# Adaptive-norm bias rows added by VectorE from two staging buffers instead of by a TensorE matmul

## The chip, the cores and the metric

The kernel runs on all 8 cores of one Trainium2 chip, without traffic between them: each core takes 16 sample tokens and 64 of the 512 prompt tokens. A core has TensorE (PE, matmuls), VectorE (DVE), ScalarE (ACT), GpSimd (POOL) and SyncE (SP), each with an instruction stream of its own, and 16 DMA engines. The metric is the device time in microseconds of the slowest core; the median of several executions is given.

## The reference

One layer of a streaming encoder. What the change touches is the first line of `_adaln`; its six parts scale, shift and gate what follows.

```python
def _adaln(c, w_ada, b_ada):
    h = jax.nn.silu(c) @ w_ada + b_ada          # (1, 2048) @ (2048, 12288) + (12288,)
    return jnp.split(h[:, None, :], 6, axis=-1)
...
    sh1, sc1, g1, sh2, sc2, g2 = _adaln(c, w_ada, b_ada)
    xm = _rmsnorm(x, norm_mix) * (1 + sc1) + sh1
    fq, fk, fv, logf, bq, bk, bv, ga, gb = _mixer_inputs(xm, w_in, b_forget)
    ya, fox_state = fox_fn(fq, fk, fv, logf)
    yb, band_state = band_fn(bq, bk, bv)
    merged = jax.nn.sigmoid(ga) * (ya @ w_branch_fox) + jax.nn.sigmoid(gb) * (yb @ w_branch_band)
    x = x + g1 * (merged @ w_out)
    xf = _rmsnorm(x, norm_ffn) * (1 + sc2) + sh2
    x = x + g2 * _peer(xf, w_query, sub_keys, expert_u, expert_v)
```

## The kernel before

The work has three stages. **First**, to about 190 us: the input norm, the first 8 of the 24 blocks of 512 columns of `silu(c) @ w_ada` (shift and scale of the mixer), and the first keys and values. **Second**, to about 851 us: the rest of the mixer's projections (`kv` tiles, `wide` tiles for queries and gates), both attentions, and 14 more blocks of the adaptive norm, numbers 8 to 21. **Third**: branch products, `w_out`, the norm, the query product, VectorE's search for the top keys, the last two blocks 22 and 23, then the gathers of expert rows from memory, first `expert_u`, then `expert_v`.

All large weights come through one ring of 8 buffers of 512 KB (`weight_raw`), loaded by SP in one fixed order; a load waits until the buffer eight tiles back is free. A "whole" tile (adaptive norm, caches) goes to PE as it is. A "split" tile (`kv`, `wide`) is first rounded by ACT to a high half (line 172), from which POOL or DVE takes the low half (line 183); three pairs of these halves rotate.

One block of the adaptive norm is 8 tiles of two chunks each. For each of the 16 chunks PE multiplies the 32-column condition (two columns of it are used) with 512 weight columns (line 238), and puts the product into one quarter of a PSUM bank: `q` picks partitions 0, 32, 64 or 96. After the fourth chunk stands the bias matmul (line 233): a row of `ident` picks the block's row out of `b_late`, 16 rows of 512 columns, and adds it into the first quarter; from there on the quarters are shifted by one. DVE copies the bank out (`copy`, line 250), PE adds the quarters and spreads the two rows over the 80 tokens (`turn`, line 261), and DVE takes the result (`keep`): blocks 8 to 21 go to the staging buffer `ada_staged` (line 280), from which ACT's queue stores them to memory (`store`, line 287), to be loaded into `ada_rows` in the third stage (line 1121); blocks 22 and 23 go into `ada_rows` directly (line 276).

The order of the second stage is written out once, in `mix_schedule`: a list of steps that every engine walks through. `some_ada(3)` or `some_ada(4)` puts three or four tiles of the adaptive norm between other work, first the stores that have come due, then the turns, then the tiles. So a block's turn stands behind its last tile by one such call, and its store by two. At every step ACT first rounds the split tiles that have come due and then does the step's own part; DVE first takes the low halves. An engine's stream is in order: what waits holds all behind it, on ACT the DMA issues as well as the roundings.

Of the kernel before, what the change touches and what calls it, by code (L numbers as in the profile page):

```python
# [23 lines left out]
D = 2048  # L24
# [186 lines left out]
class Ada:  # L211
# [3 lines left out]
    def __init__(self, c, ws, k):  # L215
# [4 lines left out]
        self.staged = c.sb("ada_staged", [OWN, WIDE])  # L220
        self.dram = c.nc.dram_tensor("ada_tokens", [ADA_BLOCKS - ADA_FIRST, OWN, WIDE], F32, kind="Internal").ap()
        self.rows_ready, self.cond_ready = c.sem("ada_rows_ready"), c.sem("cond_ready")
        self.stored = c.sem("ada_stored")

    def multiply_tile(self, pe, n, i):
# [4 lines left out]
        if i == 2 and n >= ADA_FIRST:  # L230
            m = n - ADA_FIRST
            pick = self.k["ident"][0:ADA_BLOCKS - ADA_FIRST, m:m + 1].broadcast_to([ADA_BLOCKS - ADA_FIRST, QUAD])
            pe.matmul(bank[0:QUAD, :], pick, self.k["b_late"][:], start=False, stop=False, skip_group_check=True)
        w = self.ws.next_whole(pe)
        for kk in range(KPT):
            chunk = i * KPT + kk
            q = (chunk + (n >= ADA_FIRST and chunk >= 4)) % 4
            mm = pe.matmul(bank[q * QUAD:(q + 1) * QUAD, :], self.cond_act[:, chunk, :], w[:, kk * WIDE:(kk + 1) * WIDE],  # L238
                           start=(chunk < 4), stop=(chunk >= DC - 4), skip_group_check=True)
# [25 lines left out]
    def keep(self, dve, n):  # L265
# [7 lines left out]
        else:  # L273
            m = n - ADA_FIRST
            if n >= ADA_LATE:
                dve.tensor_copy(self.late[:, m * WIDE:(m + 1) * WIDE], a[0:OWN, :]).then_inc(c.out_read, 1)
                return
            if m:
                dve.wait_ge(self.stored, 16 * m)
            op = dve.tensor_copy(self.staged[:], a[0:OWN, :])  # L280
        op.then_inc(c.out_read, 1)

    def store(self, act, n, read):

        m = n - ADA_FIRST
        act.wait_ge(self.c.out_read, read)
        act.dma_start(self.dram[m], self.staged[:]).then_inc(self.stored, 16)
# [189 lines left out]
def mix_stage(c, inp, ws, ada, k, y_t, gate_rows, proj, logf_out):  # L477
# [4 lines left out]
    with ExitStack() as tmp:  # L482
# [64 lines left out]
        with nc.Block() as block:  # L547
# [238 lines left out]
            def _(act):  # L786
# [16 lines left out]
                for step in steps:  # L803
# [45 lines left out]
                    elif name == "gate_store":  # L849
                        act.wait_ge(wide_read, QUERIES + step[1] + 1)  # L850
                        act.dma_start(gate_rows[step[1]], staged[:]).then_inc(gate_stored, 16)
                    elif name == "ada_store":
# [9 lines left out]
                act.wait_ge(ada.stored, 16 * (ADA_LATE - ADA_FIRST))  # L862
# [194 lines left out]
def final_stage(c, inp, ws, ada, k, y_t, gate_rows, x_own, idx_t, gate_t, x_norm, ada_rows, y_out):  # L1057

    nc = c.nc
    with ExitStack() as tmp:  # L1060
# [50 lines left out]
        with nc.Block() as block:  # L1111
            @block.sync
            def _(sp):
# [12 lines left out]
                sp.dma_start(gain, inp["norm_ffn"].broadcast_to([OWN, D])).then_inc(small_in, 16)  # L1126
                ws.load(sp, out)
# [376 lines left out]
LATER = ("ident", "add_heads", "add_tokens", "b_late", "b_forget", "mask", "pick_heads", "head_rows", "new_mask", "iota", "ungroup")  # L1504
# [70 lines left out]
def shared_layout(a):  # L1575
# [26 lines left out]
    for t in range(OWN):  # L1602
# [7 lines left out]
        "b_late": np.ascontiguousarray(b_ada[2 * D:].reshape(-1, WIDE)),  # L1610
# [73 lines left out]
```

## Time and profile before

| | us |
|---|---|
| Median of 3 runs | 1579.28 (1579.22 to 1595.87) |
| Profiled execution | 1586.06 |
| Its span on the slowest core (core 6) | 1584.3 |
| Spans of the eight cores | 1553.6 to 1584.3 |
| PE busy | 1410.5 (89%) |
| DVE busy | 575.3 (36%) |
| ACT busy | 267.5 (17%) |
| POOL busy | 323.2 (20%) |

The profile is of one execution; all of its times in this document are of core 6, counted from the start of its span, where no other core is named. Busy shares are means over stages that have different limits, so a stage is read by itself. The granted clock is the share of full speed at which PE ran.

### The profile page before, as it was taken

The numbers are of one execution on the slowest core, as the hardware profiler recorded it, in microseconds if no ns is written. First come the engines' busy times: TensorE is split into PE (matmuls) and PEld (weight loads), VectorE is DVE, ScalarE is ACT, GpSimd is POOL, SyncE is SP. The second block draws the span as 40 slices with busy tenths as digits, with TensorE's granted clock in tenths as the row PEclk, the third lists the DMA queues.
The fourth block names the chain that finished last, engine by engine and source line by source line (L and its number), as shares of the span: only waits on it lengthen the run. The fifth ranks groups of instructions, "written<-read, shape, count | busy, mean of one in ns | idle before, by whom it ended". The sixth has DMA issues, their size and how long they took to land. (4 is left out here: it accounts for less than half of the span.)

```text
span 1584.3 us, 16931 instructions; the slowest of 8 cores (1553.6 to 1584.3 us)
## 1 busy us (share of the span) xinstructions
PE 1410.5 (89%) x7088; PEld 843.1 (53%) x7088; DVE 575.3 (36%) x939; ACT 267.5 (17%) x366; POOL 323.2 (20%) x240
## 2 busy tenths in 40 slices
PE   6899998999999989999979978986667667999997
PEld 4377762687777767688844323734444442222221
DVE  3244544222333322132343113696777773000002
ACT  2122333222222212122222001111111110000000
POOL 0233110122222212132201000003323322223320
PEclk9799987788999989999989999999999999999998
DMA  9999688567677775776579997889999999999995
GB/s 289 326 287 288 194 252 254 168 213 241 215 238 242 240 252 194 237 238 208 204 243 309 328 300 271 275 265 333 343 330 345 337 338 341 332 343 338 340 334 200
DMA packets 103004, 436.64 MB, mean 276 GB/s; under 512 B 15896, under 2 KB 16160, under 8 KB 81440
## 3 DMA queue, kind: packets, MB, share of 16 engines
q1 hardware_dynamic: 71136, 259.36, 50.3%
q0 software_dynamic: 23040, 167.78, 30.9%
q10 hardware_dynamic: 8752, 8.42, 1.8%
q8 instruction: 56, 0.92, 0.2%
q14 instruction: 20, 0.16, 0.0%
HBM read 429.94 MB, written 5.57 MB: 275 GB/s over the span
## 5 line engine op out<-in xcount | busy, mean ns | idle before, releaser
L183 POOL TENSOR_TENSOR weight_lo<-weight_raw,weight_hi 128x1024 fp32r<-128x1024 f32 x64 | 155.3, 2436 | 534.5 <-ACT weight_hi L172 534.4
L172 ACT ACTIVATE weight_hi<-weight_raw 128x1024 fp32r<-128x1024 f32 x160 | 169.3, 1059 | 544.0 <-PE psum L324 233.9
L1244 PE MATMUL psum<-expert_rows,group_weights 128*32 128x512 f32 x640 | 245.4, 598 | 5.7 <-DVE group_weights L1457 5.4
L1446 DVE CUSTOM_DVE_ANT_0 expert_rows<-expert_rows,psum 128x2048 f32<-128x2048 f32 x80 | 183.1, 2288 | 67.2 <-DMA expert_rows<-in_expert_u,expert_index 65.9
L1234 PE MATMUL psum<-token_hi,pick_token 128*128 128x512 f32 x320 | 135.0, 422 | 77.5 <-DVE hidden L1446 76.7
L183 DVE TENSOR_TENSOR weight_lo<-weight_raw,weight_hi 128x1024 fp32r<-128x1024 f32 x96 | 122.1, 1276 | 141.5 <-ACT weight_hi L172 141.5
L324 PE MATMUL psum<-xm_hi,weight_hi 128*128 128x264 f32 x768 | 163.0, 295 | 2.4 <-DVE value_or_pad L1041 1.2
L1244 PEld LDWEIGHTS psum<-expert_rows,group_weights 128*32 128x32 f32 x640 | 63.5, 110 | 187.2 <-issue 150.1
L324 PE MATMUL psum<-xm_lo,weight_hi 128*128 128x264 f32 x768 | 160.6, 292 | 0.0
L324 PE MATMUL psum<-xm_hi,weight_lo 128*128 128x264 f32 x768 | 160.4, 291 | 0.0
L238 PE MATMUL psum<-weight_raw,const_cond 128*32 128x512 f32 x768 | 139.1, 662 | 13.9 <-DMA weight_raw<-in_w_ada 13.9
L1498 POOL DMA_INDIRECT expert_rows<-in_expert_u,expert_index x80 | 75.1, 939 | 370.6 <-DVE expert_index L1432 206.8
L324 PEld LDWEIGHTS psum<-xm_hi,weight_hi 128*128 128x128 f32 x768 | 124.3, 197 | 7.5 <-issue 5.3
L1235 PE MATMUL psum<-token_lo,pick_token 128*128 128x512 f32 x320 | 126.5, 395 | 0.0
L1234 PEld LDWEIGHTS psum<-token_hi,pick_token 128*128 128x128 f32 x320 | 60.7, 190 | 122.7 <-DVE hidden L1446 109.5
L324 PEld LDWEIGHTS psum<-xm_lo,weight_hi 128*128 128x128 f32 x768 | 123.8, 196 | 0.0
L324 PEld LDWEIGHTS psum<-xm_hi,weight_lo 128*128 128x128 f32 x768 | 123.6, 197 | 0.0
L1498 POOL DMA_INDIRECT expert_rows<-in_expert_v,expert_index x80 | 74.9, 937 | 174.6 <-PE psum L1244 157.7
L1462 DVE COPY weight_raw<-psum 128x512 f32<-128x512 f32 x4 | 2.5, 685 | 245.9 <-PE psum L1244 245.9
L295 PE MATMUL psum<-weight_hi,xm_hi 128*80 128x512 f32 x192 | 81.4, 424 | 11.0 <-DVE weight_lo L183 7.1
L296 PE MATMUL psum<-weight_lo,xm_hi 128*80 128x512 f32 x192 | 78.5, 409 | 0.0
L297 PE MATMUL psum<-weight_hi,xm_lo 128*80 128x512 f32 x192 | 78.3, 408 | 0.0
(237 smaller groups left out, 1380.2 us busy)
## 6 DMA issues: line engine op xcount, KB each, us to landing
weight_raw<-in_w_ada SPq DMA_DIRECT2D x192, 512.0 KB, 7.8
weight_raw<-in_w_wide SPq DMA_DIRECT2D x96, 512.0 KB, 7.7
weight_raw<-in_w_kv SPq DMA_DIRECT2D x48, 512.0 KB, 6.3
weight_raw<-in_w_branch SPq DMA_DIRECT2D x32, 512.0 KB, 9.0
weight_raw<-in_w_out SPq DMA_DIRECT2D x32, 512.0 KB, 7.8
weight_raw<-in_w_peer_query SPq DMA_DIRECT2D x32, 512.0 KB, 5.0
weight_raw<-in_w_kv_first SPq DMA_DIRECT2D x16, 512.0 KB, 9.1
x_features<-in_x_features SPq DMA_DIRECT2D x4, 1056.0 KB, 12.5
```

Of the source, the lines that this page charges most:

```text
L172: act.activation(self.hi[j % SPLIT][:], self.raw[:, n % RAW], ACT.Copy).then_inc(self.rounded, 1)
L183: eng.tensor_tensor(self.lo[j % SPLIT][:], self.raw[:, n % RAW], self.hi[j % SPLIT][:].bitcast(F32), ALU.subtract).then_inc(self.divided[w ...
L238: mm = pe.matmul(bank[q * QUAD:(q + 1) * QUAD, :], self.cond_act[:, chunk, :], w[:, kk * WIDE:(kk + 1) * WIDE], start=(chunk < 4), stop=(c ...
L295: pe.matmul(out, x_hi(chunk), w_hi[:, at], start=(chunk == 0), stop=False, skip_group_check=True)
L296: pe.matmul(out, x_hi(chunk), w_lo[:, at], start=False, stop=False, skip_group_check=True)
L297: mm = pe.matmul(out, x_lo(chunk), w_hi[:, at], start=False, stop=(chunk == tiles * KPT - 1), skip_group_check=True)
L324: mm = pe.matmul(out[h][:, 0:HALF], w[:, at], x[:, chunk, h * HALF:(h + 1) * HALF], start=(chunk == 0 and j == 0), stop=(chunk == DC - 1 a ...
L1234: pe.matmul(out, one, x_hi[:, at], start=True, stop=False)
L1235: mm = pe.matmul(out, one, x_lo[:, at], start=False, stop=True)
L1244: mm = pe.matmul(c.bank(n)[g * QUAD:(g + 1) * QUAD, :], wide_w[:, t, :], rows[:, i % RING, n * WIDE:(n + 1) * WIDE], start=(t < GROUPS), s ...
L1446: dve.tensor_tensor_reduce(out=rows[:, t % RING, :], in0=rows[:, t % RING, :], in1=c.bank(4 * (t % 2), 4), scale=1.0, scalar=0.0, op0=ALU. ...
L1498: pool.indirect_dma_start(out=rows[:, i % RING, :], out_offset=None, in_=table, in_offset=bass.IndirectOffsetOnAxis(ap=idx_t[:, t:t + 1], ...
```

## The change

The bias matmul is gone, and with it the constant `b_late` in SBUF and the shift of the quarters: chunk `i` goes to quarter `i % 4`. The staging buffer becomes two, used in turn. At the first tile of a block in the second stage, ACT's queue brings the block's 512 bias values into one of them, repeated on 80 partitions (`load_bias`), once the store of the block before the last has landed; DVE then adds the turned product to them in place, and ACT's queue stores the sum as before. Each buffer has a semaphore for the load and one for the store. For the two late blocks one load, on SP's queue behind `norm_ffn`, brings 1024 bias values on 80 partitions into `ada_rows`, where DVE adds in place.

```diff
@@ class Ada
-        self.staged = c.sb("ada_staged", [OWN, WIDE])
+        self.staged = [c.sb(f"ada_staged{b}", [OWN, WIDE]) for b in range(2)]
...
-        self.stored = c.sem("ada_stored")
+        self.stored = [c.sem(f"ada_stored{b}") for b in range(2)]
+        self.bias_in = [c.sem(f"ada_bias_in{b}") for b in range(2)]
+        self.late_bias_in = c.sem("ada_late_bias_in")
@@ def multiply_tile
-        if i == 2 and n >= ADA_FIRST:
-            m = n - ADA_FIRST
-            pick = self.k["ident"][0:ADA_BLOCKS - ADA_FIRST, m:m + 1].broadcast_to([ADA_BLOCKS - ADA_FIRST, QUAD])
-            pe.matmul(bank[0:QUAD, :], pick, self.k["b_late"][:], start=False, stop=False, skip_group_check=True)
...
-            q = (chunk + (n >= ADA_FIRST and chunk >= 4)) % 4
+            q = chunk % 4
@@ def keep
-            if n >= ADA_LATE:
-                dve.tensor_copy(self.late[:, m * WIDE:(m + 1) * WIDE], a[0:OWN, :]).then_inc(c.out_read, 1)
-                return
-            if m:
-                dve.wait_ge(self.stored, 16 * m)
-            op = dve.tensor_copy(self.staged[:], a[0:OWN, :])
+            rows = self.late[:, m * WIDE:(m + 1) * WIDE] if n >= ADA_LATE else self.staged[m % 2][:]
+            if n < ADA_LATE:
+                dve.wait_ge(self.bias_in[m % 2], 16 * (m // 2 + 1))
+            else:
+                dve.wait_ge(self.late_bias_in, 16)
+            op = dve.tensor_tensor(rows, a[0:OWN, :], rows, ALU.add)
         op.then_inc(c.out_read, 1)
+
+    def load_bias(self, act, n, bias):
+
+        m = n - ADA_FIRST
+        if m >= 2:
+            act.wait_ge(self.stored[m % 2], 16 * (m // 2))
+        act.dma_start(self.staged[m % 2][:], bias[:, m * WIDE:(m + 1) * WIDE].broadcast_to([OWN, WIDE])).then_inc(self.bias_in[m % 2], 16)
 
     def store(self, act, n, read):
...
-        act.dma_start(self.dram[m], self.staged[:]).then_inc(self.stored, 16)
+        act.dma_start(self.dram[m], self.staged[m % 2][:]).then_inc(self.stored[m % 2], 16)
@@ mix_stage, scalar
+                    elif name == "ada" and step[1] >= ADA_FIRST and step[2] == 0:
+                        ada.load_bias(act, step[1], inp["b_late"])
@@ final_stage, sync
                 sp.dma_start(gain, inp["norm_ffn"].broadcast_to([OWN, D])).then_inc(small_in, 16)
+                sp.dma_start(ada_rows[:, early * WIDE:], inp["b_late"][:, early * WIDE:].broadcast_to(
+                    [OWN, (ADA_BLOCKS - ADA_LATE) * WIDE])).then_inc(ada.late_bias_in, 16)
                 ws.load(sp, out)
```

On PE, in the middle of the second stage (a call with the first four tiles of block 15; `const_cond` is the condition, `const_b_late` the bias), the stream before has

```order
L238 MATMUL psum<-weight_raw,const_cond 32x512 [waits weight_loaded5]
L238 MATMUL psum<-weight_raw,const_cond 32x512
L233 MATMUL psum<-const_b_late,const_ident 32x512
L238 MATMUL psum<-weight_raw,const_cond 32x512 [waits weight_loaded6]
L238 MATMUL psum<-weight_raw,const_cond 32x512
```

and now

```order
L236 MATMUL psum<-weight_raw,const_cond 32x512 [waits weight_loaded5]
L236 MATMUL psum<-weight_raw,const_cond 32x512
L236 MATMUL psum<-weight_raw,const_cond 32x512 [waits weight_loaded6]
L236 MATMUL psum<-weight_raw,const_cond 32x512
L236 MATMUL psum<-weight_raw,const_cond 32x512 [waits weight_loaded7]
```

so the bias matmul between the second tile and the third is gone and nothing else has moved.

On ACT at the end of the second stage (the last two blocks, 20 and 21; the first store is block 20's, the second block 21's), before:

```order
L172 ACTIVATE weight_hi1<-weight_raw 128x1024 [waits weight_split_used,weight_loaded1]
L172 ACTIVATE weight_hi2<-weight_raw 128x1024 [waits weight_split_used,weight_loaded2]
L834 DMA out_kv<-kv_pair 128x4x80 [waits out_read]
L172 ACTIVATE weight_hi0<-weight_raw 128x1024 [waits weight_split_used,weight_loaded6]
L287 DMA ada_tokens<-ada_staged 80x512 [waits out_read]
L838 ACTIVATE prob,stat<-prob,stat 128x512 [waits maxed]
L848 DMA cum_or_v_bias<-in_sample_bias 128x528
L287 DMA ada_tokens<-ada_staged 80x512 [waits out_read]
```

and now:

```order
L172 ACTIVATE weight_hi1<-weight_raw 128x1024 [waits weight_split_used,weight_loaded1]
L286 DMA ada_staged1<-in_b_late 80x512 [waits ada_stored1]
L172 ACTIVATE weight_hi2<-weight_raw 128x1024 [waits weight_split_used,weight_loaded2]
L839 DMA out_kv<-kv_pair 128x4x80 [waits out_read]
L172 ACTIVATE weight_hi0<-weight_raw 128x1024 [waits weight_split_used,weight_loaded6]
L292 DMA ada_tokens<-ada_staged0 80x512 [waits out_read]
L843 ACTIVATE prob,stat<-prob,stat 128x512 [waits maxed]
L853 DMA cum_or_v_bias<-in_sample_bias 128x528
L292 DMA ada_tokens<-ada_staged1 80x512 [waits out_read]
```

The load of block 21's bias has come in two roundings ahead of block 20's store; the stores stand where they stood. On DVE at the same place the sequence is the same, with L280's copy, which waited for `ada_stored` and `out_ready`, now an addition that waits for `ada_bias_in1` and `out_ready`.

On SP in the third stage the late load stands ahead of the last 24 tiles of `w_out`:

```order
L160 DMA weight_raw<-in_w_out 128x1024 [waits weight_whole_used] x8
L1129 DMA ada_rows<-ada_tokens 80x10x512
L1134 DMA expert_rows<-in_norm_ffn 80x2048
L1135 DMA ada_rows<-in_b_late 80x1024
L160 DMA weight_raw<-in_w_out 128x1024 [waits weight_whole_used] x24
```

Before, the same rows stood there without the one that reads `in_b_late`.

## Rows read from the trace of the kernel before

**Rows 1.** The page: share of the DMA engines in tenths, 40 slices.

```profile
DMA  9999688567677775776579997889999999999995
```

**Rows 2.** Stretches: length, busy us (records) by engine, clock, DMA share, GB/s.

```profile
300.00:800.00 500.00, 486.63 (x3324) 378.50 (x3323) 143.82 (x223) 118.31 (x121) 110.60 (x46) 0.95 0.66 220
800.00:855.00 55.00, 42.15 (x248) 22.33 (x248) 24.72 (x36) 14.27 (x16) 1.73 (x1) 0.91 0.84 282
885.00:985.00 100.00, 85.52 (x219) 31.60 (x218) 22.74 (x37) 5.00 (x10) 0.00 (x0) 0.95 0.95 306
```

**Rows 3.** PE's waits from 300 to 800 us: total, times, longest.

```profile
PE psum L771 <- DMA weight_raw<-in_fox_v: 3.2, 2, 2.9
```

**Rows 4.** The tile const_b_late: duration in ns, min/median/max.

```profile
L233 PE MATMUL psum<-const_b_late,const_ident x32: 587/611/1057, 191.1 to 1055.5; 16*32 16x512 f32 x32
```

**Rows 5.** Timeline of PE, block 14: start, us, operation.

```profile
441.79 1.06 PE L238 MATMUL psum<-weight_raw,const_cond 128*32 128x512 f32 x8
442.79 1.04 PE L233 MATMUL psum<-const_b_late,const_ident 16*32 16x512 f32 x2
443.75 1.07 PE L238 MATMUL psum<-weight_raw,const_cond 128*32 128x512 f32 x8
```

**Rows 6.** The same of block 9.

```profile
244.50 1.24 PE L233 MATMUL psum<-const_b_late,const_ident 16*32 16x512 f32 x2
245.66 1.26 PE L238 MATMUL psum<-weight_raw,const_cond 128*32 128x512 f32 x8
```

**Rows 7.** The tile ada_staged: durations in ns, its idle time, its landings.

```profile
L280 DVE COPY ada_staged<-psum x14: 679/687/689, 243.4 to 817.9; 80x512 f32<-80x512 f32 x14
L287 ACTq DMA_DIRECT2D ada_tokens<-ada_staged x14: 310/320/442, 251.9 to 820.4; - x14
...
  DMA ada_tokens<-ada_staged: 8.4, 1
...
DMA to landing us min/median/max: 1.9/2.7/7.8
```

**Rows 8.** Timeline of DVE, end of the second stage.

```profile
817.94 0.69 DVE L280 COPY ada_staged<-psum 80x512 f32<-80x512 f32 x1 [8.35 <-DMA ada_tokens<-ada_staged]
...
821.44 2.35 DVE L183 TENSOR_TENSOR weight_lo<-weight_raw,weight_hi 128x1024 fp32r<-128x1024 f32 x2
```

**Rows 9.** Timeline of ACT, same place.

```profile
799.89 1.06 ACT L172 ACTIVATE weight_hi<-weight_raw 128x1024 fp32r<-128x1024 f32 x1 [3.59 <-DMA weight_raw<-in_w_wide]
...
811.62 1.06 ACT L172 ACTIVATE weight_hi<-weight_raw 128x1024 fp32r<-128x1024 f32 x1 [10.67 <-DMA weight_raw<-in_w_wide]
811.62 0.31 ACTq L287 DMA_DIRECT2D ada_tokens<-ada_staged  x1
```

**Rows 10.** Timeline of PE, same place.

```profile
807.79 1.05 PE L238 MATMUL psum<-weight_raw,const_cond 128*32 128x512 f32 x4 [0.60 <-DMA weight_raw<-in_w_ada]
...
811.73 0.47 PE L295 MATMUL psum<-weight_hi,xm_hi 128*80 128x512 f32 x1
...
814.54 1.03 PE L678 MATMUL psum<-const_ident,kv_pair 128*128 128x128 f32 x8
822.71 0.72 PE L295 MATMUL psum<-weight_hi,xm_hi 128*80 128x512 f32 x1 [7.13 <-DVE weight_lo L183]
...
827.92 0.60 PE L687 MATMUL psum<-const_ident,prob 128*128 128x128 f32 x4
```

**Rows 11.** The tile ada_rows: an operation of DVE on PSUM and SBUF.

```profile
L1337 DVE TENSOR_TENSOR expert_rows<-psum,ada_rows x4: 686/686/687, 932.3 to 976.7; 80x512 f32<-80x512 f32 x4
```

**Rows 12.** PE's waits, 750 to 870 us: core 3, then core 7.

```profile
PE psum L295 <- DVE weight_lo L183: 3.8, 1, 3.8
...
PE psum L295 <- DVE weight_lo L183: 7.3, 1, 7.3
```

**Rows 13.** The chain that ended last, in order of time: start, us.

```profile
914.19 19.12 DMA weight_raw<-in_w_out
```

**Rows 14.** DMA from 917 to 920 us.

```profile
DMA packets 324, 0.68 MB, mean 227 GB/s; under 512 B 5, under 2 KB 5, under 8 KB 324
```

More of the change, by code:

```diff
@@ L861, in _ @@
                 act.wait_ge(gate_stored, 16 * 2 * NBLK)
-                act.wait_ge(ada.stored, 16 * (ADA_LATE - ADA_FIRST))
+                for b in range(2):
+                    act.wait_ge(ada.stored[b], 16 * (ADA_LATE - ADA_FIRST) // 2)
                 act.wait_ge(logf_stored, 16)
@@ L1503 @@
 FIRST = (("ones", P), ("add_features", 2), ("b_first", 2 * DC), ("norm_mix", DC))
-LATER = ("ident", "add_heads", "add_tokens", "b_late", "b_forget", "mask", "pick_heads", "head_rows", "new_mask", "iota", "ungroup")
+LATER = ("ident", "add_heads", "add_tokens", "b_forget", "mask", "pick_heads", "head_rows", "new_mask", "iota", "ungroup")
 CONSTS = ("cond", "first") + LATER
@@ L1609, in shared_layout @@
                                  feature_major(a["norm_mix"][0])], axis=1),
-        "b_late": np.ascontiguousarray(b_ada[2 * D:].reshape(-1, WIDE)),
+        "b_late": np.ascontiguousarray(b_ada[2 * D:][None]),
         "norm_ffn": a["norm_ffn"][0][None], "norm_final": a["norm_final"][None],
```

## The prediction

> **What bounds the kernel now.** I read the line of DMA shares over the 40 slices first: nine tenths in the first stage (slices 0 to 3), five to eight tenths in slices 4 to 20 (160 to 830 us, the second stage), nearly always nine from slice 27 on [rows 1]. The table of stretches adds PE: from 300 to 800 us PE is busy for 486.6 of 500 us with the DMA engines at 0.66, and between 885 and 985 us the DMA share is 0.95 [rows 2]. The list of PE's waits then shows how little PE waits inside the second stage: its largest entry over 500 us is 3.2 us [rows 3]. So in the second stage time is PE's instruction stream, and an instruction taken out of it moves all that follows; in the stretch after 885 us the transfers count.
>
> **The bias matmuls.** The tile's own view gives 32 records of about 611 ns for 16 matmuls: a float32 matmul leaves two records, one behind the other [rows 4]. What one costs is read from starts in the timeline: four matmuls of the block (8 records) start at 441.79, the bias at 442.79, the next four at 443.75 [rows 5]. Four ordinary matmuls of 32 columns, each on its own quarter, share one slot of 1.0 us; the bias takes a slot of 0.96 us alone. At a lower granted clock the same slot reads 1.16 us (244.50 to 245.66) [rows 6].
>
> The page "TensorE: Matmul & The Clock Gate" of the Trainium skill, on packing small matmuls, says matmuls on different tiles of the array run concurrently; by that a bias would be a quarter of a slot, and all fourteen an estimated 3.4 us. 
>
> Could the slots close up differently without the bias? The new order keeps the quarters 0,1,2,3 for each set of four chunks, so a call of two tiles is one slot, of three or four tiles two, before and after; every bias is one slot less and nothing else. Fourteen of the sixteen stand in the second stage. On this core I read ten at 0.97, three at 1.16 and one at 1.84 us (half clock): 15.0 us. From one I expect nothing: in the last call PE already waits for the last tile of w_ada (807.79, idle 0.60) [rows 10], and that tile's buffer comes free no earlier. So 14.1 us here, 13 x 0.97 = 12.6 us on a core at full clock. The two late ones run beside VectorE's search for the top keys, which is what the end waits for there: 0.
>
> **VectorE.** Its 14 copies of 80x512 out of PSUM take 687 ns [rows 7]; they and the two late ones become additions of PSUM and an SBUF tile; the nearest row is L1337, of the same shape and operands, 686 ns [rows 11]. Nothing.
>
> **The wait that goes.** One copy waits 8.4 us for the store of the block before, since both use the one buffer [rows 7]: at 817.94, after 8.35 us idle, with the score softmax and the split of the next weight tile (L183, 821.44) queued behind it on VectorE [rows 8]. The store was issued late because on ScalarE it stood behind a rounding that waited 10.67 us for w_wide; both start at 811.62 [rows 9], and the copy went on 6.3 us later. PE waits 7.13 us for that L183, until 822.71 [rows 10]. With two buffers block 13 needs no store of block 12. What is late next? The bias of block 13 is loaded on ScalarE ahead of the rounding of 799.89, which had been waiting for 3.59 us [rows 9], so it is issued near 796.3, 14 us before the addition can start at 810.8; stores of that size land in 1.9 to 7.8 us [rows 7]. VectorE then runs the mask addition and the softmax from 811.4, held only by the scores' end at 811.8, and needs from softmax to L183 the 2.2 us that it needs now: L183 near 814.5, PE's start near 815.8, against 815.6 where its queue ends. Of the 7.1 us some 6.7 go. Also, behind that idle time PE's clock is at its half level: twelve matmuls need 5.21 us (822.71 to 827.92), and 2.81 us just before (811.73 to 814.54) [rows 10]. If the idle time goes the 2.4 us go with it: 9.1 us on this core. On the others the same wait is 3.8 to 7.3 us [rows 12], median 6.4. The bounds are 3.5 us (the shortest, no clock given back) and 9.7 us (the longest, with it).
>
> **What is added.** (a) Fourteen loads of 160 KB, 2.3 MB, in 2 KB rows. At the stage's 220 GB/s [rows 2] they are 10 us of transfer, with a third of the DMA time free and PE reading tiles that were issued eight ahead; I take 0.5 us for collisions at the few places where PE waits for tiles, with 0 and 10 as the bounds. "Trainium Kernel Development and Optimization" of the Trainium skill, under its key constraints, says that DMAs from all queues share the same 16 engines and that another issuing engine saves only issue time; ScalarE's queue therefore buys the loads no bandwidth, and what hides them is the share of 0.66. (b) Fourteen issues on ScalarE; the issues of the stores, of the same kind, take 0.31 to 0.44 us [rows 7] and run beside ScalarE's own work. Bounds 0 and 6.2 us; ScalarE mostly waits for PE, so 0.5. (c) The load of the two late rows, 320 KB, on SyncE's queue between norm_ffn and the ninth tile of w_out. That tile is what the end waits for: issued at 914.19, 19.12 us [rows 13]. The transfers ahead of it run at 227 GB/s [rows 14], the whole stretch at 306 [rows 2], so 320 KB put in front of it add 1.1 to 1.4 us; I take 1.2. (d) The 32 KB of b_late and one issue less at the start: 0.
>
> **The sum.** 14.1 + 9.1 - 0.5 - 0.5 - 1.2 = 21.0 us off the profiled execution's 1586.06, which has 1.8 us around its span of 1584.3: 1565. The median of the runs is 1579.28, 0.4% less; a core at full clock gains 12.6 + 6.4 + about 2 - 2.2 = 18.8. The two give 20: **1559.5 us**, 1.25% faster.
>
> **Rivals.** (1) The tail's wait is replaced. The same stretch has ScalarE waiting twice for w_wide; if PE is held there as long by the next weight tile, only the matmuls pay: 12.6 - 2.2 = 10.4, 1569. For it: from 800 to 855 us the DMA share is 0.84 [rows 2]. Against: the tile PE waits for had been rounded from 811.62 on, before the wait began [rows 9]. (2) The second stage is fed by DMA after all, and the loads' 10 us appear as waits of PE for tiles: 1569.5. PE's waits of at most 3.2 us [rows 3] speak against it. Both end within 1%. (3) The bias shares its slot as each ordinary matmul does, and the slot stays with the others when it goes: a quarter of 0.97, fourteen times, is 3.4 us in place of 12.6, so 9.2 us less than forecast, 1568.7. The 0.96 us between starts, with nothing else started between them, is against it. It is what the first of the two pages above, "TensorE: Matmul & The Clock Gate" of the Trainium skill, would have. (4) Slower: every addition now needs its bias landed, and the load stands in ScalarE's order behind roundings that wait for PE or for tiles, up to 10.67 us [rows 9]. If an addition comes to wait for its load, it holds L183 and the softmax as the store did, 9.5 us a time. Three of the fourteen turn the sum, four make it 1% slower; six give +57 - 20, 1616. Against it: each load stands seven tiles ahead of its addition.
>
> **How the numbers follow.** Forecast 0.62; (1) 0.14; (2) 0.08; (3) 0.04; (4) 0.04; the rest, 0.08, is a larger gain, if cores whose clock is capped get back more (24 to 28 us). A measurement of this kernel tells about 1%, 15.8 us, from no change. The forecast's own spread, 15 to 24 us, lies beyond it for nine parts in ten; with the larger gain that is 0.64 for faster by over 1%, 0.32 within, 0.04 slower. The range takes in (1) to (3) and the larger gain in part: 1551 to 1571.
>
> **What would show it.** In the new profile: no matmul on const_b_late, and the block's next four matmuls 1.0 us after the four before; VectorE's addition at 0.69 us; no wait for a store, and none over 0.5 us for ada_bias_in; PE's 7 us gap before the wide tile gone and the clock there at its upper level; the span's second stage ending 21 to 23 us earlier, and the wait for the ninth tile of w_out about 1 us longer. The prediction is wrong if PE stands waiting for w_wide or w_ada where the gap was, or if ScalarE's queue shows the loads held by their stores.

## The result, and the profile after

| | before | changed |
|---|---|---|
| Median, us (range, runs) | 1589.69 (1573.87 to 1689.75, 20) | 1572.81 (1558.37 to 1583.37, 20) |
| Profiled execution: span, us | 1584.3 (core 6) | 1570.9 (core 4) |
| Spans of the eight cores | 1553.6 to 1584.3 | 1540.9 to 1570.9 |

Ratio of changed to before: **0.990, 95% interval [0.987, 0.993]**, 1.0% faster. (Medians and ranges hold all executions; the ratio leaves out those in which the cores of one die ran at a lower clock, hence it is nearer to 1 than the two medians.) The forecast gain, 1.25%, lies inside the interval; the measured time, 1572.81 us, lies above the forecast 1559.5 and outside its range, 1551 to 1571.

Times of the changed kernel are of core 4, where no other is named. First the page, the line of DMA shares and the group that holds the adaptive norm's matmuls:

```profile
DMA  9988777777777776876699997889999999999995
...
L236 PE MATMUL psum<-weight_raw,const_cond 128*32 128x512 f32 x768 | 138.2, 673 | 18.2 <-DMA weight_raw<-in_w_ada 18.0
```

The line answers to [rows 1]: in the second stage it has six to eight tenths where five to eight stood. No group has `const_b_late` any more. Stretches, beside [rows 2]:

```profile
300.00:800.00 500.00, 482.47 (x3391) 380.58 (x3390) 146.93 (x228) 120.22 (x122) 111.09 (x46) 0.97 0.72 235
800.00:855.00 55.00, 50.02 (x237) 24.75 (x237) 23.20 (x34) 17.69 (x18) 5.72 (x3) 0.93 0.99 309
885.00:985.00 100.00, 85.62 (x250) 36.61 (x249) 23.43 (x43) 6.16 (x14) 0.00 (x0) 0.91 0.92 288
```

In the second stage the DMA share went from 0.66 to 0.72. What a bias costs on PE is best read in one call of four tiles, without a wait, on core 0 of each kernel. Before, with its bias (the first call of block 16):

```profile
500.98 1.06 PE L238 MATMUL psum<-weight_raw,const_cond 128*32 128x512 f32 x8
501.98 1.04 PE L233 MATMUL psum<-const_b_late,const_ident 16*32 16x512 f32 x2
502.95 1.07 PE L238 MATMUL psum<-weight_raw,const_cond 128*32 128x512 f32 x8
503.94 0.46 PE L295 MATMUL psum<-weight_hi,xm_hi 128*80 128x512 f32 x1
```

and changed:

```profile
498.73 1.92 PE L236 MATMUL psum<-weight_raw,const_cond 128*32 128x512 f32 x16
500.58 0.46 PE L300 MATMUL psum<-weight_hi,xm_hi 128*80 128x512 f32 x1
```

2.96 us became 1.85: the bias cost 1.11 us, not the 0.97 between two starts from which the forecast counted. The slots of the ordinary matmuls on both sides were longer too: two of them take 1.85 us when nothing stands between them, and 0.99 and 1.00 us with the bias there.

The tile `ada_staged`, beside [rows 7] (ScalarE's loads, VectorE's additions, ScalarE's stores, what VectorE waited for):

```profile
L286 ACTq DMA_DIRECT2D ada_staged<-in_b_late x14: 318/354/964, 206.3 to 783.9; - x14
L278 DVE TENSOR_TENSOR ada_staged<-psum,ada_staged x14: 677/687/687, 258.2 to 800.1; 80x512 f32<-80x512 f32 x14
L292 ACTq DMA_DIRECT2D ada_tokens<-ada_staged x14: 310/317/654, 267.5 to 803.3; - x14
...
  PE psum L259: 3.3, 3
...
DMA to landing us min/median/max: 1.9/4.1/7.8
```

The additions take the copies' 687 ns. None waits for a store or for its bias: the 8.4 us of before are gone. (The prediction counts the fourteen blocks from 0 here: its blocks 12 and 13 are blocks 20 and 21.) At the end of the second stage, on PE, beside [rows 10]:

```profile
792.78 1.05 PE L236 MATMUL psum<-weight_raw,const_cond 128*32 128x512 f32 x4 [0.57 <-DMA weight_raw<-in_w_ada]
796.15 1.05 PE L236 MATMUL psum<-weight_raw,const_cond 128*32 128x512 f32 x4 [2.33 <-DMA weight_raw<-in_w_ada]
798.09 1.96 PE L259 MATMUL psum<-ada_rows,const_add_tokens 128*80 128x512 f32 x2 [0.89 <-DVE ada_rows L248]
799.99 1.98 PE L675 MATMUL psum<-kv_pair,q_t 128*64 128x512 f32 x4
801.89 0.72 PE L300 MATMUL psum<-weight_hi,xm_hi 128*80 128x512 f32 x1
...
805.82 1.03 PE L683 MATMUL psum<-const_ident,kv_pair 128*128 128x128 f32 x8
...
811.31 0.46 PE L300 MATMUL psum<-weight_hi,xm_hi 128*80 128x512 f32 x1 [1.25 <-DVE gate_staged L987]
```

The 7 us gap before the wide tile is gone. But the wait for the last tile of `w_ada` has grown from 0.60 to 2.33 us, and behind it PE is at its lower level: the turn (L259) and the scores (L675), 1.06 and 1.08 us before the change, read 1.96 and 1.98. On VectorE and ScalarE there, beside [rows 8, 9]:

```profile
800.09 0.69 DVE L278 TENSOR_TENSOR ada_staged<-psum,ada_staged 80x512 f32<-80x512 f32 x1 [2.15 <-PE psum L259]
...
804.29 1.22 DVE L183 TENSOR_TENSOR weight_lo<-weight_raw,weight_hi 128x1024 fp32r<-128x1024 f32 x1
```

```profile
783.91 1.06 ACT L172 ACTIVATE weight_hi<-weight_raw 128x1024 fp32r<-128x1024 f32 x1 [6.50 <-DMA weight_raw<-in_w_wide]
783.92 0.37 ACTq L286 DMA_DIRECT2D ada_staged<-in_b_late  x1
...
797.42 1.06 ACT L172 ACTIVATE weight_hi<-weight_raw 128x1024 fp32r<-128x1024 f32 x1 [8.72 <-DMA weight_raw<-in_w_wide]
797.43 0.31 ACTq L292 DMA_DIRECT2D ada_tokens<-ada_staged  x1
```

The load of block 21's bias is issued at 783.92, 16.2 us ahead of its addition. The store of block 20 still goes out late, at 797.43, behind a rounding that waited 8.72 us for `w_wide`; now nobody waits for it. The first branch product starts at 835.23, on core 6 of before at 853.3: 18 us earlier, where the prediction has 21 to 23.

In the third stage, SP's queue, and the chain at the ninth tile of `w_out` [rows 13]:

```profile
895.17 0.96 SPq L1134 DMA_DIRECT2D expert_rows<-in_norm_ffn  x1
896.17 1.08 SPq L1135 DMA_DIRECT2D ada_rows<-in_b_late  x1
898.31 31.56 SPq L160 DMA_DIRECT2D weight_raw<-in_w_out  x13
```

```profile
898.31 19.28 DMA weight_raw<-in_w_out
```

PE waits 7.4 us for that tile here and 7.3 on core 6 of before. The prediction's 1 us more shows only in the median of the eight cores, 7.5 against 5.7.

**Where the time went.** In some stretches a pair of cores has its granted clock held at 0.8 while the others run at their upper level ("held down" below), and which pair it is changes from execution to execution; so single cores of two traces are poorly compared. The table holds, for every kernel of this study, the median over its eight cores of the length of each stretch, worked out from the starts of PE's matmuls: blocks 8 to 11, 12 to 15, 16 to 19 and 20 to 21 of the adaptive norm (to the last matmul of 21), the tail (from there to the first branch product), the `w_out` matmuls (first to last), and from the first gather to the end. All in us.

| kernel | 8-11 | 12-15 | 16-19 | 20-21 | tail | w_out | gathers |
|---|---|---|---|---|---|---|---|
| before | 149.5 | 165.4 | 235.7 | 48.0 | 43.7 | 62.9 | 518.9 |
| changed | 145.7 | 161.0 | 227.1 | 48.2 | 38.2 | 64.5 | 523.3 |
| x1 | 144.2 | 161.0 | 228.3 | 47.9 | 38.9 | 64.2 | 519.1 |
| x2 | 146.8 | 165.4 | 234.9 | 48.5 | 38.8 | 62.3 | 518.8 |
| x3 | 144.9 | 161.0 | 226.7 | 46.8 | 41.7 | 63.5 | 519.2 |
| x4 | 146.4 | 161.0 | 225.8 | 47.8 | 37.6 | 62.6 | 518.8 |
| x5 | 146.2 | 164.4 | 231.1 | 47.8 | 42.5 | 63.5 | 518.2 |
| x6 | 145.3 | 161.0 | 226.2 | 47.5 | 37.7 | 64.0 | 519.7 |
| x7 | 152.0 | 161.1 | 228.4 | 51.0 | 37.7 | 64.0 | 518.2 |
| x8 | 144.7 | 161.0 | 227.0 | 51.1 | 34.3 | 63.7 | 518.6 |
| x9 | 145.8 | 162.8 | 233.7 | 48.1 | 38.1 | 66.9 | 519.0 |
| x10 | 145.7 | 165.8 | 230.3 | 48.2 | 38.6 | 68.1 | 519.6 |
| x11 | 146.4 | 164.1 | 231.0 | 48.4 | 38.2 | 64.9 | 519.2 |

Blocks 12 to 15 are the clean stretch: 165.4 us on six cores of before (168.3 and 168.8 on the two whose clock is held down there), 160.9 to 161.1 on every core of the changed kernel: 1.1 us for each of four biases. For the fourteen blocks together before has 599.2 us, the changed kernel 582.9, x1 582.2, x3 581.1 and x4 580.6; but the two cores that are held down raise before's median. Its six others have 597.0, and x2, which keeps the biases and has no core held down, 595.9. The 4 us longer gathers of the changed kernel's profile did not come back in x1.

### The profile page after: what moved, and what is told of

The parts are those of the page before. It is cut to its first block and busy times, and to the rows that moved or that the text cites. A ratio compares the mean times of both kernels' runs of the same rounds, so it can differ in the third digit from the quotient of the medians.

```text
span 1570.9 us, 16885 instructions; the slowest of 8 cores (1540.9 to 1570.9 us)
## 1 busy us (share of the span) xinstructions
PE 1396.7 (89%) x7056; PEld 842.4 (54%) x7056; DVE 582.8 (37%) x939; ACT 267.5 (17%) x366; POOL 324.0 (21%) x240
## 5 line engine op out<-in xcount | busy, mean ns | idle before, releaser
L183 POOL TENSOR_TENSOR weight_lo<-weight_raw,weight_hi 128x1024 fp32r<-128x1024 f32 x64 | 156.2, 2444 | 512.8 <-ACT weight_hi L172 512.6
L183 DVE TENSOR_TENSOR weight_lo<-weight_raw,weight_hi 128x1024 fp32r<-128x1024 f32 x96 | 121.2, 1265 | 130.0 <-ACT weight_hi L172 129.9
L329 PEld LDWEIGHTS psum<-xm_hi,weight_hi 128*128 128x128 f32 x768 | 121.1, 191 | 7.7 <-issue 5.5
```

Source lines behind the costliest of these rows:

```text
L183: eng.tensor_tensor(self.lo[j % SPLIT][:], self.raw[:, n % RAW], self.hi[j % SPLIT][:].bitcast(F32), ALU.subtract).then_inc(self.divided[w ...
L329: mm = pe.matmul(out[h][:, 0:HALF], w[:, at], x[:, chunk, h * HALF:(h + 1) * HALF], start=(chunk == 0 and j == 0), stop=(chunk == DC - 1 a ...
```

## The experiments

x1 to x4 ran on one chip, x5 to x8 on a second, x9 to x11 on a third; the median of the kernel before was 1582.70, 1583.55 and 1587.63 us there, against 1589.69 in the comparison above and 1579.28 in the three runs from which the forecast was counted.

**x1, x10: the changed kernel again.** No edit.

> The changed kernel again, beside the others on one chip. My theory, after the first measurement: the change is worth 17 to 20 us (ratio 0.987 to 0.989) wherever both kernels run together; the 1579.28 us that I subtracted from was the median of three runs and is no steady level. Rival: the change itself is worth less than the sum said because 4 us come back in the gathers of expert rows (in the two profiles the stretch from the first gather to the end grew from 519.0 to 523.0 us, median of the cores); then the profile of this run shows that stretch at 523 again, against 519 if it was that execution alone.

> The changed kernel a third time, as the neighbour of x9 and x11: ratio to before 0.989 by its two comparisons so far (0.990 and 0.989); second stage 582 us.

Measured: x1 1560.38 us, ratio 0.989 [0.983, 0.995]; x10 1571.87 us, ratio 0.988 [0.983, 0.993]. With the first comparison that is three times 1.0 to 1.2% faster, 15.9 to 19.4 us by each chip's median of before. The same kernel reads 1560.4 on one chip and 1571.9 on another.

**x2: only the last wait taken away.** The kernel before; block 21's copy goes into `s_prob`, which is free then, so it needs no store of block 20, and ScalarE waits for the stores before it writes `s_prob` again.

```diff
-            if m:
+            if m and n < ADA_LATE - 1:
                 dve.wait_ge(self.stored, 16 * m)
-            op = dve.tensor_copy(self.staged[:], a[0:OWN, :])
+            op = dve.tensor_copy(self.buffer(n), a[0:OWN, :])
...
+        ada.spare = s_prob[0:OWN, 0:WIDE]
```

> The kernel before with its bias matmuls, where only the last of the fourteen copies (block 21) goes to a second place, so that it doesn't wait for the store of block 20. My theory: the 3.8 to 7.3 us that PE waits for L183 go and 2 us of half clock with them, 5 to 9 us in all, ratio 0.994 to 0.997; of the change's gain this is the smaller part. Rival: the wait is replaced by one for the next weight tile or for the scores, gain under 2 us.

Measured: 1579.65 us, ratio 0.996 [0.991, 1.002], an interval that reaches from 0.9% faster to 0.2% slower; the tail is 38.8 us instead of 43.7. Of the other stretches only blocks 8 to 11 differ by more than 1 us, 146.8 against 149.5, and there two cores of before are held down. PE's waits in the tail on core 1, where L183's was 7.1 us on core 6 of before and 3.8 to 7.3 on others [rows 10, 12]:

```profile
PE psum L298 <- DVE gate_staged L985: 1.6, 1, 1.6
PE psum L312 <- DMA weight_raw<-in_w_branch: 1.4, 1, 1.4
PE psum L238 <- DMA weight_raw<-in_w_ada: 1.3, 1, 1.3
```

So by the profile the store's wait is worth 4.9 us, 0.31% of 1582.7; the ratio's 0.36% does not tell that from nothing, but agrees with it. The executions in which every core's mean clock is 0.96 or more tell it better: five of x2, 1561.13 to 1566.03 us, median 1563.09, and five of before, 1566.04 to 1571.38, median 1568.24. Next in line come the gate's copy and the tiles of `w_branch`. These were late next, and the forecast had a price for neither.

**x3: only the bias matmul taken away.** The kernel before without line 233 and its shift of the quarters; the biases of blocks 8 to 23 are left out.

```diff
-        if i == 2 and n >= ADA_FIRST:
-            ...
-            pe.matmul(bank[0:QUAD, :], pick, self.k["b_late"][:], start=False, stop=False, skip_group_check=True)
-            q = (chunk + (n >= ADA_FIRST and chunk >= 4)) % 4
+            q = chunk % 4
```

> The kernel before without the bias matmuls and with nothing in their place (the biases of blocks 8 to 23 are left out), one staging buffer as before. My theory: each of thirteen or fourteen slots of 0.97 to 1.1 us goes, 13 to 15 us, and the wait for the store in the tail stays at 6 to 8 us; ratio 0.990 to 0.992. Rival A (a bias shares its slot with three others): 3.4 us, 0.998. Rival B (the second stage is fed by DMA): under 5 us, and PE's waits for w_ada grow by as much as the matmuls gave up.

Measured: 1559.83 us, ratio 0.986 [0.980, 0.992]. The blocks 8 to 21 take 581.1 us together, 14.8 less than x2's 595.9, and the changed kernel has 582.9, 582.2 and, with x4's order, 580.6: the matmuls are the whole of that gain, and the fourteen loads that the changed kernel has in their place cost 0 to 2 us. The store's wait is still there, 6.7 us of VectorE's time on core 4:

```profile
  DMA ada_tokens<-ada_staged: 6.7, 1
```

**x4, x11: the late load moved.** The changed kernel; the load of the two late biases stands behind the tiles of `w_peer_query`.

```diff
-                sp.dma_start(ada_rows[:, early * WIDE:], ...).then_inc(ada.late_bias_in, 16)
                 ws.load(sp, out)
                 sp.dma_start(keys, inp["sub_keys"]).then_inc(keys_in, 16)
+                ws.load(sp, end - (ADA_BLOCKS - ADA_LATE) * WIDE_TILES)
+                sp.dma_start(ada_rows[:, early * WIDE:], ...).then_inc(ada.late_bias_in, 16)
                 ws.load(sp, end)
```

> The changed kernel with the load of the two late bias rows moved on SyncE's queue from ahead of w_out to behind w_peer_query, where the DMA engines are nearly idle while VectorE searches. My theory: the 1.3 us by which it delays the ninth tile of w_out come back and nothing else changes: 1.3 us below the changed kernel, ratio to before 0.986 to 0.988. Rival: PE's wait there is for the adaptive-norm rows and norm_ffn rather than for this load: no change against the changed kernel in the profile (PE's wait for w_out stays at 7.4 to 8.5 us).

> x4_late_load_moved again, beside the changed kernel on the same chip. Theory: the late load costs the w_out part 1.2 to 1.5 us, and moved it costs nothing: 0.1% below x10, ratio 0.987 to 0.988, w_out part 63 us against 64.3. Rival: it is no gain at the end, since the gathers behind take up what comes earlier; the ratio equals that of x10. The difference is under what the medians can tell; the lengths of the w_out part and of the gathers in the profile are to tell it.

Measured: x4 1573.66 us, ratio 0.987 [0.977, 0.996], against x1's 0.989; x11 1579.76 us, ratio 0.989 [0.983, 0.995], against x10's 0.988. The `w_out` part is 62.6 us against x1's 64.2, and 64.9 against x10's 68.1. On the slowest cores of x1 and of x4, in this order, what PE waits for the ninth tile:

```profile
PE psum L314 <- DMA weight_raw<-in_w_out: 11.1, 1, 11.1
```

```profile
PE psum L314 <- DMA weight_raw<-in_w_out: 7.0, 1, 7.0
```

Single cores scatter here; the median of the eight cores for this wait is 5.7 us before, 7.5, 7.7 and 7.3 in the changed kernel, x1 and x10, and 5.6 and 4.8 in x4 and x11. So the late load costs PE some 2 us of waiting, and its stretch 1.6 us on one chip and 3.2 on another, where cores are held down in this stretch too. The whole kernel's time does not resolve it, and the first pair's sign turns in the second. Nor are the DMA engines idle where the load went, as the expectation has it: it is issued at 996.77 us on core 5 of x4, and from 1000 to 1020 us their share is 0.90. As a version it beats the changed kernel by nothing that these runs can show.

**x5: the bias as wide as its neighbours.** The kernel before; the bias matmul picks with 128 rows, the rows of `b_late` filled up with zeros, so that it has the tile shape of the others.

```diff
-            pick = self.k["ident"][0:ADA_BLOCKS - ADA_FIRST, m:m + 1].broadcast_to([ADA_BLOCKS - ADA_FIRST, QUAD])
+            pick = self.k["ident"][:, m:m + 1].broadcast_to([P, QUAD])
```

> The kernel before with its bias matmuls, where the bias array and the picking column have 128 rows in place of 16 (rows 16 to 127 of the bias are zero), so that a bias matmul is of the same tile of the array, 128 by 32, as its neighbours. My theory (the slot of its own comes from the change of tile): the bias and the next matmuls start within 0.05 us of each other; a call of three tiles costs two slots in place of three, one of four tiles (9 matmuls) still three; so 3 to 7 us of the 14 to 17, ratio 0.996 to 0.998. Rival (a bias matmul is slow for its few rows, or because its data comes from another place): it keeps 0.96 us to itself, ratio 1.0.

Measured: 1572.56 us, ratio 0.995 [0.991, 1.000]. PE on core 0, the same place of a block:

```profile
497.00 1.07 PE L238 MATMUL psum<-weight_raw,const_cond 128*32 128x512 f32 x8
497.88 0.59 PE L233 MATMUL psum<-const_b_late,const_ident 128*32 128x512 f32 x1
497.89 0.61 PE L238 MATMUL psum<-weight_raw,const_cond 128*32 128x512 f32 x3
498.31 0.59 PE L233 MATMUL psum<-const_b_late,const_ident 128*32 128x512 f32 x1
498.32 1.44 PE L238 MATMUL psum<-weight_raw,const_cond 128*32 128x512 f32 x5
499.69 0.47 PE L295 MATMUL psum<-weight_hi,xm_hi 128*80 128x512 f32 x1
```

Now the bias shares its slot: three ordinary records start 10 ns behind it. Still the call takes 2.69 us against 2.96 with the 16-row bias and 1.85 with none, because eight chunks and a bias are nine matmuls for four quarters, and the ninth opens a third slot. Blocks 12 to 15, all in calls of four tiles, agree: 164.4 us, 0.25 us less per bias than before, 0.85 more than without. So of the bias's 1.1 us, 0.25 came from its odd shape and 0.85 from its being the ninth. "TensorEngine Tiling (Array Packing)" of the Trainium skill says under its key properties that a change of tiling mode drains the engine; the two cases agree with it, at 0.25 us for a way there and back; what passes in PE in that time no run shows.

**x6: two loads instead of fourteen.** The changed kernel; only blocks 8 and 9 have their bias loaded, and from block 10 on the additions wait for the buffer's store instead. The sums of blocks 10 to 21 pile up in the two buffers, so their values are not the reference's.

```diff
     def load_bias(self, act, n, bias):
         m = n - ADA_FIRST
         if m >= 2:
-            act.wait_ge(self.stored[m % 2], 16 * (m // 2))
+            return
```

> The changed kernel with two of the fourteen loads of bias rows (blocks 8 and 9); the later additions pile onto what the buffer held, so the rows of blocks 10 to 21 are wrong sums. My theory: twelve loads of 160 KB and their issues on ScalarE cost under 1 us, so the second stage is as long as in the changed kernel (582 to 583 us from block 8 to block 21's last matmul, median of the cores) within 1 us. Rival (the loads' 10 us of transfer are partly on the path): the stretch gets shorter by 3 us or more, and PE's waits for w_ada and w_wide with it.

Measured: 1564.15 us, ratio 0.990 [0.984, 0.995]. Blocks 8 to 21 take 579.9 us in all against x1's 582.2, 2.3 us for twelve loads, no more than the scatter between the changed kernel's 582.9 and x4's 580.6, which both have all fourteen.

**x7: the loads tripled.** The changed kernel; for each block two further DMAs of the same size, from the same rows into memory, on the same queue, and the addition waits for all three.

```diff
+        for r in range(2):
+            act.dma_start(self.extra[r, m], bias[:, m * WIDE:(m + 1) * WIDE].broadcast_to([OWN, WIDE])).then_inc(self.bias_in[m % 2], 16)
...
-                dve.wait_ge(self.bias_in[m % 2], 16 * (m // 2 + 1))
+                dve.wait_ge(self.bias_in[m % 2], 48 * (m // 2 + 1))
```

> The changed kernel with each of the fourteen bias loads issued three times on ScalarE's queue, twice of them into memory of its own; the addition waits for all three. It doubles and triples the suspected cost: 4.6 MB of transfers and 28 issues more. My theory: under 2 us more than the changed kernel in the second stage. Rival: 10 us per 2.3 MB, 20 us more; or, if ScalarE's issues delay the roundings, 28 times 0.3 us, 8 us more.

Measured: 1572.44 us, ratio 1.000 [0.995, 1.005]: with 4.6 MB more the ratio leaves nothing of the gain. Blocks 8 to 21 take 594.1 us in all, 12 more than in x1. The cost is uneven, and the kernel's time is that of the slowest core: cores 0, 2, 4 and 6 take 600.5 to 607.0 us, the four others 584.4 to 587.6 (x1: 574.2 to 588.1, without such an order). Why these four was not tried. Two thirds of that lie before block 12 (152.0 against 144.2). Core 0 from 190 to 340 us, first x7 and then x1:

```profile
190.00:340.00 150.00, 130.98 (x776) 87.21 (x775) 61.26 (x90) 42.46 (x43) 20.04 (x9) 0.94 0.86 257
```

```profile
190.00:340.00 150.00, 137.41 (x822) 91.43 (x822) 66.07 (x95) 44.70 (x45) 20.86 (x10) 0.93 0.80 252
```

and PE's waits there, x7's:

```profile
PE psum L653 <- DVE q_rows L985: 9.5, 2, 6.9
...
PE psum L237 <- DMA weight_raw<-in_w_ada: 2.7, 2, 1.8
```

In x1 the first of these is 5.7 us, and no wait for `w_ada` is in the list. The start of the second stage is thus much nearer to its DMA limit (0.80) than the stage's mean of [rows 2].

**x9: the issues without the bytes.** As x7, each extra DMA one row of 2 KB.

```diff
-            act.dma_start(self.extra[r, m], bias[:, m * WIDE:(m + 1) * WIDE].broadcast_to([OWN, WIDE]))...
+            act.dma_start(self.extra[r, m, 0:1, :], bias[:, m * WIDE:(m + 1) * WIDE])...
```

> The changed kernel with two further loads per block of blocks 8 to 21, as in x7_loads_tripled, but of one row of 2 KB each instead of 80 rows: 28 issues more on ScalarE's queue, 57 KB instead of 4.6 MB; additions wait for all three loads. x7 lost 12 us of second stage against x1_changed_again, 4 us of it before block 12 and the rest after. Theory: the bytes cost, in competition with the weight tiles of a stage that is nearer to its DMA limit before 300 us than its mean share says; then this kernel stands at the level of x1, ratio to before 0.989, second stage from block 8 to the last tile of block 21 582 us. Rival: the issues cost (0.5 to 0.6 us each, up to 1.6, on the queue that also rounds w_wide and w_kv); then this kernel stands with x7: ratio near 1.000, the same stretch 590 to 594 us. In between: both.

Measured: 1572.82 us, ratio 0.990 [0.985, 0.995], x10 beside it 0.988. Blocks 8 to 21 take 589.3 us in all against x10's 589.0, and blocks 8 to 11 145.8 against 145.7 (x7: 152.0). On core 0 the waits for `q_rows` and `w_ada` are 5.7 and 0.3 us. Twenty-eight more issues on ScalarE's queue cost nothing that can be seen; the bytes are what x7 paid for. "Trainium Kernel Development and Optimization" of the Trainium skill, under its key constraints, says that DMAs of all queues share 16 engines and that another issuing engine saves issue time only. The pair x7 and x9 agrees with the first half, as bytes asked for by ScalarE's queue delay the tiles of SyncE's; the second half no run here tests.

**x8: the wait for w_ada.** x4, with the last tiles of the adaptive norm split by two wide tiles.

```diff
+    some_ada(4)
+    some_wide(2)
     some_ada(len(ada))
```

> The changed kernel with the late load behind w_peer_query (as in x4) and the last call of the adaptive norm cut in two: four tiles, two wide tiles, the last three tiles. My theory: the 2 to 3 us that PE waits for w_ada in that call in the changed kernel, since the last tile's buffer comes free only 4 us before, are filled by the wide tiles: 2 us below x4, the tail's order otherwise unchanged; ratio to before 0.984 to 0.988. Rival: the wait moves to the wide tiles, whose roundings wait for the same full ring: no gain over x4.

Measured: 1563.27 us, ratio 0.990 [0.986, 0.995]. The tail falls to 34.3 us and blocks 20 to 21 grow to 51.1, since two wide tiles have changed sides. From the start of block 8 to the first branch product it is 620.3 us against x4's 618.5: no gain. PE's waits for `w_ada` are 2.3 us in three pieces on the slowest core, against 3.0 in x4. That PE waits for the same transfers wherever its own work is placed fits this; it was not shown tile by tile.

## Why the prediction was wrong, and where it was right

**The step that failed is the base of the sum**: "The median of the runs is 1579.28 ... The two give 20: 1559.5 us". The range came from the spread of the change's terms alone and gave the level none. That median was of three runs, 1579.22, 1579.28 and 1595.87, the lower two 0.06 us apart; the comparison with the changed kernel had 1589.69 in 20 runs, and the three chips of the experiments 1582.70 to 1587.63. From 1589.69 the forecast gain of 20 us gives 1569.7, 3.1 us from the measured 1572.81. The changed kernel alone read 1560.4, 1571.9 and 1572.8.

In that comparison the times of each kernel fall in two groups with nothing between them. Of the twenty of before eight lie from 1573.87 to 1579.28 us, ten from 1588.35 to 1597.97, two above 1687; of the changed kernel's twenty seven lie from 1558.37 to 1563.14, thirteen from 1571.23 to 1583.37. The base was the upper edge of before's lower group, and the forecast 1559.5 lies in the changed kernel's lower group; the two medians of twenty lie in the upper ones. Between the medians of the lower groups, 1578.3 and 1561.0, are 17.3 us, and between those of the upper ones, 1591.2 and 1573.9, the same. The group goes with the clock: in the changed kernel's seven the mean granted clock of every core is 0.964 or more, in the thirteen that of the slowest core is 0.937 to 0.954.

The traces show how a pair that is held down makes the difference. In the changed kernel's profile it is cores 4 and 5: they come to block 8 at 206.1 and 204.9 us, the six others at 189.2 to 192.4. Before, it is cores 6 and 7. From 220 to 380 us, the first line core 5, the second core 6 (the slowest):

```profile
220.00:380.00 160.00, 151.97 (x954) 103.34 (x954) 63.83 (x91) 45.88 (x46) 25.85 (x13) 0.98 0.69 247
...
220.00:380.00 160.00, 152.88 (x805) 98.99 (x807) 57.47 (x83) 42.66 (x43) 22.21 (x10) 0.78 0.66 212
```

805 matmul records against 954 in the same time. Core 6 takes 165.3 us for blocks 8 to 11, and the median of the six cores that are not held down is 147.4: a core that is held down carries 14 to 18 us more than the others, in both profiles. On the third chip six or more cores of each profile had over 40 us of it in the second stage, and blocks 12 to 15 of the same kernel took 165.8 us instead of 161.0. What decides whether a pair is held down, and whether the chips differ in more than this, was not shown.

**The bias matmuls** (forecast 12.6 to 14.1 us): a slot each, as forecast, mis-sized at 0.97 us; it is 1.11, so 15.5 for fourteen. Against x2, which has the biases and ran beside them, x3 took 14.8 us less for the fourteen blocks, x1 13.7 and x4 15.3. So the term came out near its size, but unevenly, and in part by luck. Blocks 12 to 15 gave the plain 4.4. Blocks 8 to 11 gave less: 147.4 against 144.2 to 146.4, in a stretch that is nearer to its transfers (x7). Blocks 20 and 21 gave nothing in the changed kernel, where PE comes to the last tiles of `w_ada` before they do: two biases, where the forecast had allowed for one; in x3, without the loads, they gave 1.2. Blocks 16 to 19 gave 7.4 to 8.6. There PE's granted clock is at its lower level for a few short times (half the clock), and cores with equal half-clock time differ by the plain 4 us (10.2 us of it: 229.6 and 230.2 before, 225.7 in the changed kernel; 20.5 us: 235.6 to 236.9 against 231.8 to 233.4). The rest is less of such time, 18.8 us before and 11.9 after in the median; x2, which keeps the bias, has 17.1, and x3, which has none, 10.2. The single cores of one kernel have from 3.4 to 20.5, so that it goes with the bias is suggested rather than shown, and why was not tried. The prediction also gave a reason for the slot of its own, the change of tile shape, and sided with the page on tiling. x5 shows that this is 0.25 us of the 1.11; the rest is the place in the order.

**The tail** (forecast 9.1 us on the slowest core, 8.4 on others): the wait went as forecast, PE's gap with it, but 4.8 to 6.1 us came (x1, x2, the changed kernel, x4), the forecast's step "Of the 7.1 us some 6.7 go ... the 2.4 us go with it" being the one that was mis-sized. (Its 6.4 us "on the others" is the median of all eight cores; the other seven have 6.1.) What it left out is what is late next. On core 4, whose clock came back there and was lost elsewhere, against core 6 of before: the gap and its slow matmuls give 9.5; the two groups behind the last tile of `w_ada`, 798.09 to 801.89 instead of 809.73 to 811.73, take 1.8 back, the twelve matmuls up to 805.82 1.1, and the gate's copy 0.9 (1.25 against 0.34 us). That leaves 5.7. But the clock is not the whole of it. On core 0 PE is at its upper level through that tail, and still it is 38.1 us against 43.3. PE's waits there, before and changed:

```profile
PE psum L295 <- DVE weight_lo L183: 6.8, 1, 6.8
PE psum L309 <- PEq L547: 0.7, 1, 0.7
```

```profile
PE psum L300 <- DVE gate_staged L987: 1.8, 1, 1.8
PE psum L314 <- PEq L552: 2.5, 1, 2.5
```

The gate's copy takes 1.8 us there, where PE did not wait for it before, and the end of the stage (L547, then L552), where all engines meet ahead of the branch products, 1.8 more. On seven of the eight cores the wait for the gate's copy is 1.8 us, against at most 1.2 before. From 800 to 855 us the DMA share is 0.99 where 0.84 stood. Rival (1) was right in kind, wrong in size and in place: the waits that grew are for `w_ada`, ahead of the gap, and for the gate's copy and the stage's end, behind it, not for `w_wide`.

**The loads** (forecast 1.0 us in all): 0 to 2 us by x3, 2.3 for twelve by x6, and no wait for a bias in the changed kernel's profile. The 10 us of rival (2) did not come for these 2.3 MB; x7's next 4.6 MB cost 12. Rival (4) did not happen, and x9's triple issues did not bring it about. **The late load** (forecast 1.2 us): 1.3 to 1.6 us by the changed kernel and x1 against before, 1.6 and 3.2 by x4 and x11. Rival (3), that the bias shares its slot, is x5: it can, but only with 128 rows, and even then the ninth matmul costs 0.85 us, not a quarter of a slot.

**The sum.** By the table's rows x1 gains 4.8 us in the tail and pays 1.3 in `w_out`; from block 8 to the end of block 21 it gains 17.0 against before's 599.2 and 13.7 against x2's 595.9, which no held core raises. That is 20.5 or 17.2 us in all. The ratios give 15.9 to 19.4 and the two groups of executions 17.3, so it is 17.2 that they bear out, and the forecast 20 was some 3 us too much, nearly all of it in the tail.

## What to carry to other kernels

A median of three runs is no base for an absolute forecast: give the level its own spread (here 1579 to 1590 us for one kernel) beside that of the change. Before comparing stretches of two traces, look which cores are held down: here two of eight made the bias matmuls look 2 to 3 us dearer than they are. A small matmul among packed ones costs nearly a whole slot if it is the first of the next set, however many quarters it fills, so count matmuls per call against the quarters. And ask of every gap that is closed, what is late next and at what clock: here a tile that PE had waited 0.60 us for held it 2.33.

## What the runs showed that was not expected

- 160 KB loads beside a stage with a mean DMA share of 0.66 are nearly free (14 of them, about 0 to 2 us), the next 28 cost 12 us in the median of the cores, 0.43 us each: two thirds of that at the stage's beginning, where the share was already 0.80. Four cores of the eight carry most of it.
- Twenty-eight more DMA issues on ScalarE's queue cost nothing (589.3 against 589.0 us).
- The 16-row matmul between 128-row ones costs 0.25 us beyond what its place in the order costs.
- A clock held at 0.8 wanders between pairs of cores from execution to execution: cores 6 and 7 for about 150 us before, cores 4 and 5 in the changed kernel's profile (0.81 from 75 to 190 us, the six others 0.99), and on the third chip six or more cores in each profile. The two groups of times in the first comparison, 13 us apart, go with it.
